# State-space pass: the back rotation's cosine product, the sum and the carry copy move from GpSimd to VectorE

**Profile.** How to read it: one execution, slowest core, us unless ns; L and a number is a source line. 1 busy time by engine, 2 the same in 40 slices (tenths; PEclk the granted TensorE clock), 3 DMA queues, 4 the chain that set the end, 5 groups by cost and what they waited for, 6 DMA issues and landing times.

```text
span 2206.3 us, 29016 instructions
## 1 busy us (share of the span) xinstructions
PE 2153.9 (98%) x11206; PEld 2046.0 (93%) x11206; DVE 1494.6 (68%) x2314; ACT 1052.1 (48%) x1412; POOL 359.3 (16%) x381
## 2 busy tenths in 40 slices
PE   7998999999999999999999999999999999999997
PEld 4555899999999999999999999999999999999996
DVE  8688565868567568985666567566668885664444
ACT  5363532656444465654434555444456464432322
POOL 6223111011221102421100001111002411100001
PEclk9998999999999999999999999999999999999999
DMA  8896433333345345743353333335346633343331
GB/s 254 249 284 185 136 115 115 115 120 119 104 158 179 103 154 184 225 145 124 115 177 120 110 119 117 120 119 176 130 133 165 173 117 107 121 153 119 118 121 61
DMA packets 200552, 317.67 MB, mean 144 GB/s; under 512 B 97184, under 2 KB 131616, under 8 KB 200160
## 3 DMA queue, kind: packets, MB, share of 16 engines
q1 hardware_dynamic: 200288, 315.58, 46.4%
q0 software_dynamic: 128, 0.23, 0.0%
HBM read 287.07 MB, written 29.08 MB: 143 GB/s over the span
## 4 chain that ended last, share of the span: by engine, by line
PE 86%; DVE 7%; ACT 3%; issue 1%; POOL 1%; DMA 1%; SPq 0%; POOLq 0%; DVEq 0%; ACTq 0%
PE acc L1098 26%; PE acc L1100 25%; PE acc L1099 25%; PE acc L1194 5%; DVE w_hl L1313 1%; PE acc L1206 1%; DVE act_hl L1313 1%; POOL tmp L758 1%; DVE x_acc L1313 1%; PE acc L1228 1%; DVE rstd L1439 1%; PE acc L1219 1%; PE acc L1218 1%; DMA zs<-g_dram 1%; ACT act_hl L1067 1%
## 5 line engine op out<-in xcount | busy, mean ns | idle before, releaser
L1098 PE MATMUL acc<-act_hl,w_hl 128*128 128x416 f32 x2448 | 866.7, 354 | 13.0 <-DVE act_hl L1313 6.4
L1099 PE MATMUL acc<-act_hl,w_hl 128*128 128x416 f32 x2448 | 854.3, 349 | 0.0
L1100 PE MATMUL acc<-act_hl,w_hl 128*128 128x416 f32 x2448 | 854.1, 349 | 0.0
L1313 DVE TENSOR_TENSOR w_hl<-w_raw,w_hl 128x1024 fp32r<-128x1024 f32 x416 | 516.2, 1255 | 59.9 <-ACT w_hl L859 59.2
L1098 PEld LDWEIGHTS acc<-act_hl,w_hl 128*128 128x128 f32 x2448 | 460.7, 188 | 23.8 <-DVE act_hl L1313 9.4
L859 ACT ACTIVATE w_hl<-w_raw 128x1024 fp32r<-128x1024 f32 x416 | 431.0, 1051 | 75.1 <-DMA w_raw<-in_w_ffn 61.8
L1099 PEld LDWEIGHTS acc<-act_hl,w_hl 128*128 128x128 f32 x2448 | 461.4, 188 | 2.3 <-issue 1.9
L1100 PEld LDWEIGHTS acc<-act_hl,w_hl 128*128 128x128 f32 x2448 | 460.6, 188 | 1.5
L1313 DVE TENSOR_TENSOR x_acc<-x_acc,acc 128x416 f32<-128x416 f32 x480 | 265.9, 584 | 163.8 <-PE acc L1100 159.9
L758 POOL TENSOR_TENSOR tmp<-tmp 128x416 f32<-128x416 f32 x117 | 150.1, 1283 | 1103.6 <-ACT tmp L870 852.5
L1098 PE MATMUL acc<-ff_hl,w_hl 128*128 128x416 f32 x880 | 312.1, 355 | 3.9 <-issue 2.0
(11 more groups left out here) (200 smaller groups left out, 1838.3 us busy)
## 6 DMA issues: line engine op xcount, KB each, us to landing
w_raw<-in_w_ffn SPq DMA_DIRECT2D x330, 512.0 KB, 3.7
w_raw<-in_w_in SPq DMA_DIRECT2D x60, 512.0 KB, 3.6
w_raw<-in_w_out SPq DMA_DIRECT2D x40, 512.0 KB, 3.3
s5y<-y_dram SPq DMA_DIRECT2D x48, 256.0 KB, 4.6
x_acc<-in_x SPq DMA_DIRECT2D x4, 1664.0 KB, 7.4
out_y<-x_acc SPq DMA_DIRECT2D x8, 832.0 KB, 6.5
s5v<-v_dram SPq DMA_DIRECT2D x48, 128.0 KB, 4.4
w_raw<-in_w_glu SPq DMA_DIRECT2D x10, 512.0 KB, 3.5
```

The costliest lines, as they stand in the source:

```text
L1098: pe.matmul(out, w(0), x(0), start=first, stop=False)
L1099: pe.matmul(out, w(0), x(1), start=False, stop=False)
L1100: return pe.matmul(out, w(1), x(0), start=False, stop=last)
L1313: return v.tensor_tensor(out, x, y, op)
```

**Old kernel.**

- median of three runs: 2207.15 us
- the profiled execution: time, span: 2208.05 us, 2206.3 us
- TensorE busy: 2153.9 us (98%)
- VectorE busy: 1494.6 us (68%)
- ScalarE busy: 1052.1 us (48%)
- GpSimd busy: 359.3 us (16%)
- mean granted TensorE clock: 0.993
- chain that ended last: PE 86%, DVE 7%, ACT 3%, POOL 1%

**Task.**

```python
def _layer(x, conv_buf, lru_h, ssm_re, ssm_im, p):
    h = _rmsnorm(x, p['norm_mix'])
    z = jnp.einsum('btd,de->bte', h, p['w_in'])            # 1024 -> 512 xl, 512 gl, 512 us
    ...
    y_lru = (hl * jax.nn.gelu(gl.astype(jnp.float32))).astype(dt)      # conv, gates, RG-LRU scan
    ys, new_re, new_im = _s5(us, ssm_re, ssm_im, ...)
    g = jax.nn.gelu(ys)
    y_ssm = (g * jax.nn.sigmoid(jnp.einsum('bte,ef->btf', g, p['ssm_w_glu']) + p['ssm_b_glu'])).astype(dt)
    mix = jnp.concatenate([_rmsnorm(y_lru, p['norm_lru_out']), _rmsnorm(y_ssm, p['norm_ssm_out'])], axis=-1)
    x = x + jnp.einsum('bte,ed->btd', mix, p['w_out'])
    h2 = _rmsnorm(x, p['norm_ffn'])
    ff = jax.nn.silu(jnp.einsum('btd,df->btf', h2, p['w_gate'])) * jnp.einsum('btd,df->btf', h2, p['w_up'])
    x = x + jnp.einsum('btf,fd->btd', ff, p['w_down'])     # d_ff = 2816

def _s5(u, h_re, h_im, ...):          # per group: state x = lambda * x + B u, complex
    ...
    _, _, xr, xi = lax.associative_scan(_cplx_combine, (ar, ai, bur, bui), axis=1)
    y = jnp.einsum('ghp,blgp->blgh', cr, xr) - jnp.einsum('ghp,blgp->blgh', ci, xi)
```

**Patch.** VectorE makes the cosine product and the sum behind its sine product, and the carry copy behind the sum. GpSimd's branch for the pass is gone, and so are the semaphores by which the two engines handed over (`w_done`, `p_made`); the queue's table loads wait on `x_made`. TensorE's and ScalarE's programs are the same.

```diff
--- before.py
+++ after.py
@@ -411,7 +411,7 @@
         z_st, u_in = [sem(f"z_st{e}") for e in range(KL)], [sem(f"u_in{e}") for e in range(KL)]
         v_in, y_in, t_in = [[sem(f"{n}_in{i}") for i in range(k)] for n, k in (("v", 3), ("y", 3), ("t", 3))]
         t_wide = [sem(f"t_wide{i}") for i in range(WIDE)]
-        w_done, p_made, x_made, p_done = sem("w_done"), sem("p_made"), sem("x_made"), sem("p_done")
+        x_made, p_done = sem("x_made"), sem("p_done")
         g_st, ys_in = [sem(f"g_st{e}") for e in range(KL)], [sem(f"ys_in{e}") for e in range(KL)]
         g_hi, g_lo, yssm_done = sem("g_hi"), sem("g_lo"), sem("yssm_done")
         nrm, nrm_hi, nrm_lo = sem("nrm"), sem("nrm_hi"), sem("nrm_lo")
@@ -668,7 +668,7 @@
                     gt = gi * GP + j
                     if gi == 0 and j + 3 < GP:
                         if j >= 2:
-                            sp.wait_ge(p_made, j - 1)
+                            sp.wait_ge(x_made, j - 1)
                         if j == 1 or j == 3:
                             for n in range(3):
                                 sp.wait_ge(t_st[n][(j + 3) // 2], 64)
@@ -677,7 +677,7 @@
                         load_t(gt + 2)
                     elif gi and j < GP and gt > GP and gt + 1 < NG * GP:
                         if gt >= GP + 2:
-                            sp.wait_ge(p_made, gt - 1)
+                            sp.wait_ge(x_made, gt - 1)
                         load_t(gt + 1)
                     if j >= 2 and gt + 1 < NG * GP:
                         sp.wait_ge(m_full, USE[("y5", gi, j - 2)] + 1)
@@ -780,27 +780,6 @@
                 elif kind in HALVES and halved("n" + kind[1:-1], b):
                     po.wait_ge(sum_hi, HALVED[("n" + kind[1:-1], b)] + 1)
                     po.tensor_tensor(sum_hl[1][:], tmp[:, 2, :], sum_hl[0][:].bitcast(F32), ALU.subtract).then_inc(sum_lo, 1)
-                elif kind == "s5" and j < GP:
-                    gi, t, s = GRP[b], j, j % 2
-                    gt, n5, w = gi * GP + j, cols5(gi), cols5(gi) + 2
-                    tab, made, turned, states_ = table_of(gt), s5w[w][s], s5p[w], s5x[w][s]
-                    po.wait_ge(w_done, gt + 1)
-                    if gt >= 2:
-                        n = gt - 2
-                        po.wait_ge(m_full, USE[("y5", n // GP, n % GP)] + 1)
-                    po.tensor_tensor(turned[:, 0], made[:, 0], tab[:, 0], ALU.mult).then_inc(p_made, 1)
-                    po.wait_ge(p_made, gt + 1)
-                    k = prompts(gi)
-                    cols = [((0, w), (0, w))] if gi < NG - 1 else \
-                        [((0, k), (0, k)), ((k, n5), (k + 1, w - 1)), ((n5, w), (k, w))]
-                    for (p0, p1), (c0, c1) in cols:
-                        step = 1 if p1 - p0 == c1 - c0 else c1 - c0 - 1
-                        ins = po.tensor_tensor(states_[:, :, p0:p1], turned[:, 0, :, c0:c1:step], made[:, 1, :, c0:c1:step],
-                                               ALU.add)
-                    ins.then_inc(x_made, 1)
-                    po.wait_ge(x_made, gt + 1)
-                    ends = 1 + (gi == NG - 1)
-                    po.tensor_copy(carry5[:, 2 * t:2 * t + 2, 0:ends], states_[:, :, n5:n5 + ends]).then_inc(p_done, 1)
                 elif kind == "ck":
                     po.wait_ge(kj_free, 2 * j + 2)
                     po.wait_ge(bb_done, 1)
@@ -1486,13 +1465,10 @@
                 gt, s = gi * GP + t, t % 2
                 n5, w, k = cols5(gi), cols5(gi) + 2, prompts(gi)
                 tab, prod, into, made = table_of(gt), s5prod[w], s5in[w], s5w[w][s]
+                turned, states_ = s5p[w][:, 0], s5x[w][s]
                 v.wait_ge(table_sem(gt), t_loads(gt))
                 key = ("v5", gi, t)
                 bank = wait_m(v, key)
-                if gt >= 2:
-                    v.wait_ge(x_made, gt - 1)
-                if gt >= GP:
-                    v.wait_ge(p_done, gt - GP + 1)
                 parts = s5_parts(gi)
                 inner = acc[:, bank, 0:2 * n5].rearrange("p (q c) -> p q c", q=2)
 
@@ -1514,7 +1490,19 @@
                 link(v.tensor_tensor_scan(made[:, 0].rearrange("p q c -> p (q c)"), tab[:, 2].rearrange("p q c -> p (q c)"),
                                           into[:].rearrange("p q c -> p (q c)"), 0.0, MUL, ADD))
                 tt(made[0:NP_, 1], made[NP_:P, 0], tab[NP_:P, 1], MUL)
-                tt(made[NP_:P, 1], made[0:NP_, 0], tab[0:NP_, 1], MUL).then_inc(w_done, 1)
+                tt(made[NP_:P, 1], made[0:NP_, 0], tab[0:NP_, 1], MUL)
+                link(tt(turned, made[:, 0], tab[:, 0], MUL))
+                if gt >= 2:
+                    n = gt - 2
+                    v.wait_ge(m_full, USE[("y5", n // GP, n % GP)] + 1)
+                cols = [((0, w), (0, w))] if gi < NG - 1 else [((0, k), (0, k)), ((k, n5), (k + 1, w - 1)), ((n5, w), (k, w))]
+                for (p0, p1), (c0, c1) in cols:
+                    step_ = 1 if p1 - p0 == c1 - c0 else c1 - c0 - 1
+                    ins = tt(states_[:, :, p0:p1], turned[:, :, c0:c1:step_], made[:, 1, :, c0:c1:step_], ADD)
+                ins.then_inc(x_made, 1)
+                v.wait_ge(x_made, gt + 1)
+                ends = 1 + (gi == NG - 1)
+                v.tensor_copy(carry5[:, 2 * t:2 * t + 2, 0:ends], states_[:, :, n5:n5 + ends]).then_inc(p_done, 1)
 
             hidden = []
             for step in STEPS:
```

**Predicted.** The prediction took TensorE to bound the kernel nearly everywhere, with VectorE handing the chain its work in the opening's passes. Sum: 2207 + 5.5 (opening) + 4 (groups 1 and 2) = 2216.5 us; predicted 2216 us, range 2209 to 2227.

**Outcome.** Change in run time: +0.98%.

With the change the kernel takes 2228.60 us (median of four runs, 2227.77 to 2228.89) against 2206.79 us for the kernel before in the same series: 1.0098 of it, 95% interval 1.0086 to 1.0110, so 21.8 us slower. The forecast was 2216 us, 2209 to 2227.

The account below looks back on a forecast made before the run.

Parts of the forecast that it names:

- VectorE's order carries the opening: Opening's state-space passes, about 124 to 181 us: VectorE has hardly any idle time left and hands the chain its work.
- 0.95 us a pass: VectorE's added time per pass: product and sum 0.38 us each, a copy like the 0.16 us carry read, two short waits.
- the opening ends 5.5 us later: The opening's term in the sum: 5.5 us of added time.
- eight pushes: Before TensorE's start at 172.14 us: eight full pushes, 7.6 us; the ninth pass exchanges 2.4 for 0.8; 6.0 us later.
- VectorE's idle 2.4 us near 182 us absorb two passes: Opening, near 182 us: VectorE's 2.4 us of idle time take up the added time of the next two passes.
- push and shorten about equally: Opening's last passes: the time each adds to VectorE's order and its shorter tail about cancel.
- the later two groups cost 2 us each: Groups 1 and 2, after the opening: 2 us added on each, put as an estimate.
- Busy TensorE, little slack: Groups 1 and 2: TensorE is busy, VectorE already at 82.43 of 100 and 107.14 of 125 us; some 15 more each.
- the shorter tail might turn it into a gain, about 2202 us: Opening: TensorE's queued products absorb VectorE's backlog, waits for GpSimd's sum, 5.9 us, go; chance of faster 0.06.

**Why the prediction was wrong in size, and what was right.**

The main cause: the change makes each of the 48 passes 0.8 to 0.9 us longer on VectorE, in the three stretches where VectorE has almost no idle time left, and TensorE, which sets the time, then waits there for what VectorE makes late. The number that shows it: the whole change costs 21.8 us (2228.60 us); with about 1.06 us of other work left out of each pass (the forward rotation's sine product and subtraction), so that a pass is about as long as before, the same change takes 2200.40 us, 7.4 us less than the kernel before in that series. Everything else that the change brings was in that run too (GpSimd's absence, the tables' later release, VectorE's waits on its own results), so these do not cost the 21.8 us. The other way round, with nothing taken from GpSimd and VectorE making the same three operations a second time, the kernel took 2250.01 us: VectorE's added time is enough by itself. How much of the 7.4 us the change gives is open: the pass was 0.14 us shorter than before, which makes up to 2.2 us by an estimate, and its front was shorter.

- *That VectorE's order carries the opening, and 0.95 us a pass.* Right. Starts of two passes in a row lie 3.97 us apart (168.25 and 172.22 us) where they were 3.08 (163.46 and 166.54): 0.89 us. The tail, from the end of VectorE's sine product to TensorE's start, is 0.85 us, forecast at 0.8.
- *That the opening ends 5.5 us later.* Too low; 8.2 us, and 8.0 us with the change made in the opening alone. The forecast first had TensorE's start behind nine passes 6.0 us later, from eight pushes of 0.95 us less 1.6 us of shorter tail. It came 4.0 us later: the eight pushes, 7.1 us at 0.89 each, left VectorE only 5.6 us late, since its other operations got shorter with GpSimd gone (near 130 us a copy from 0.50 to 0.17 us and an operation just behind it from 0.91 to 0.65). That VectorE's idle 2.4 us near 182 us absorb two passes held: VectorE was 7.5 us late ahead of them and 4.8 us behind them, and the pause was gone. The step that failed is the last, that the passes behind it push and shorten about equally. Two passes on, VectorE was 7.8 us late: 0.9 us for each pass, and two operations near 190 us took 0.73 and 1.06 us instead of 0.38 each. And TensorE did not wait there for the sum, whose tail is shorter, but for an operation behind the pass that reads a product bank (`kept`), and that one takes the whole push. Before the change, VectorE and then TensorE:

```profile
183.97 1.15 DVE L1313 TENSOR_TENSOR s5prod<-acc,s5t_wide 128x208 f32<-128x208 f32 x3 [2.42 <-issue]
...
190.24 0.59 DVE L1313 TENSOR_TENSOR kept<-acc,rstd 128x416 f32<-128x416 f32 x1
...
192.54 0.47 PE L1218 MATMUL acc<-u_wide,s5y 128*128 128x104 f32 x2 [0.40 <-POOL s5x L798]
```

  and after it:

```profile
188.77 1.14 DVE L1292 TENSOR_TENSOR s5prod<-acc,s5t_wide 128x208 f32<-128x208 f32 x3
...
198.07 0.59 DVE L1292 TENSOR_TENSOR kept<-acc,rstd 128x416 f32<-128x416 f32 x1 [0.20 <-issue]
...
198.81 0.73 PE L1197 MATMUL acc<-u_wide,s5y 128*128 128x104 f32 x2 [3.49 <-DVE kept L1292]
```

  TensorE's start came 6.3 us late after a wait of 3.49 us, and its granted clock was 0.74 from 192 to 205 us where it had been 1.00. That the opening costs 8 us is itself loose: in one more execution with the same opening it was 11.8 us.
- *That the later two groups cost 2 us each.* This is the term that failed most: 10.2 and 4.5 us. "Busy TensorE, little slack" was right, but the estimate spread the lateness thin. It collects: in 836 to 855 us VectorE goes through three passes and all else without a pause, and TensorE's wait at its end grows from 0.96 to 2.81 us. A wait of 3.48 us is new at 958.94 us, and one of 0.90 us became 3.29. The first ends with a half of the weights, the other two 0.10 us after a half of the FFN's activations, all made on VectorE behind the passes.
- *What the estimate left out: the clock behind a long wait.* TensorE's timeline after the change, behind the wait of 2.81 us and some 5 us later:

```profile
857.00 0.55 PE L1077 MATMUL acc<-act_hl,w_hl 128*128 128x416 f32 x1
857.34 0.55 PE L1078 MATMUL acc<-act_hl,w_hl 128*128 128x416 f32 x1
...
861.75 0.35 PE L1077 MATMUL acc<-act_hl,w_hl 128*128 128x416 f32 x1
861.94 0.35 PE L1078 MATMUL acc<-act_hl,w_hl 128*128 128x416 f32 x1
```

  Products start 0.34 to 0.35 us apart, later 0.19: the lower and the upper level of the clock, 1.2 and 2.4 GHz. From 856.65 to 859.77 nine products took 3.1 us instead of 1.7, so 1.4 us go on top of the wait; behind the two other waits it is 1.3 us (959.43 to 962.20, eight products) and 1.9 us (1746.48 to 1750.64, twelve). Waits of 9.6 us and 4.6 us of slow clock, less the 1.9 us that the kernel before had waited ahead of the same products, make 12.3 of the two groups' 14.7 us; of the rest, waits of 0.33 and 0.70 us that the kernel before did not have make 1.0 us. The Trainium skill, "TensorE: Matmul & The Clock Gate" (Part 1, "What's actually happening"), gives these two levels, 1.2 and 2.4 GHz; the spacing agrees. Behind short waits the clock fell in some executions and not in others: a wait of 1.90 us near 680 us was followed by nine slow products in the kernel before and by none after the change, and with the change in the opening alone slow products came behind a wait of 0.90 us. So a single profile can be 1.5 us off at each such place.
- *That the shorter tail might turn it into a gain, about 2202 us.* Not here, but with the pass kept about as long as before the kernel did get 7.4 us faster.

The cost isn't proportional to the time added. With the product alone on VectorE (0.41 us a pass, GpSimd keeping sum and copy) the kernel took 2209.59 us, which is not told from no change; with sum and copy alone on VectorE and GpSimd out (0.54 us) 2215.09 us, 0.29% slower; with all three (0.9 us) 2228.60. At 0.54 us a pass the wait that is 2.81 us with the whole change was 1.87 us, and no slow clock came behind it. Putting the late weight half ahead of the pass brought 2224.79 us, 16.8 us above the kernel before in its series instead of 21.8: the wait that had ended with that half went, and the two that end with the half of the activations, which stayed behind the pass, were still there. So place in VectorE's order is a part of the cost; how much would be left with both halves moved is not shown.

**What to carry to other kernels.**

Look at the idle time of the engine that is to take work over in the very stretch, and in its order, not at its share of the span: 68% busy hid stretches with no pause for 20 us and more. Where the added time lies ahead of something that the bounding engine waits for, lateness adds up over the stretch, and behind each of the long waits here the clock fell, for 1.3 to 1.9 us more. Ask what the bounding engine waits for: a shorter tail helps only where that is the result itself, and not an operation that stands behind it. Before giving up a helper engine, look for work to take out of the receiving engine's stretch: with a pass about as long as before, the same move was a gain.

**What the runs showed of the hardware that I had not expected.**

VectorE and GpSimd slow each other in some operations. VectorE's scan and the product behind it in the kernel before, with GpSimd's operations at the same time (two timelines, VectorE then GpSimd):

```profile
837.77 1.35 DVE L1473 TENSOR_TENSOR_SCAN tmp<-tmp,lru_st 128x416 f32<-128x416 f32 x1
...
839.22 0.78 DVE L1313 TENSOR_TENSOR y_lru<-y_lru,tmp 128x416 f32<-128x416 f32 x1
```

```profile
837.19 1.05 POOL L791 TENSOR_TENSOR s5p<-s5w,s5t 128x212 f32<-128x212 f32 x1 [1.55 <-DVE s5w L1313]
838.31 1.24 POOL L798 TENSOR_TENSOR s5x<-s5p,s5w 128x212 f32<-128x212 f32 x1
```

and the same two VectorE operations after the change, GpSimd idle:

```profile
845.56 1.08 DVE L1452 TENSOR_TENSOR_SCAN tmp<-tmp,lru_st 128x416 f32<-128x416 f32 x1
...
846.75 0.58 DVE L1292 TENSOR_TENSOR y_lru<-y_lru,tmp 128x416 f32<-128x416 f32 x1
```

The scan loses 0.27 us and the product 0.20 us to GpSimd, and GpSimd's own product takes 1451 ns at the median in the later passes against 634 ns in the opening, so what it meets on VectorE matters. The new operations take about 46 us in all (their groups in the profile after: 12.1, 6.1, 6.1, 5.4, 4.3, 4.1, 2.7, 2.6 and 2.5 us; 43 us where overlaps count once), but VectorE's busy time rose by 29.1 us: some 14 to 17 us came back from operations that GpSimd no longer slows. With GpSimd left at work and VectorE repeating its operations, the same 2490 VectorE instructions were busy for 23.4 us longer. The Trainium skill, "SBUF — State Buffer" (section "Who interferes with whom"), says that a VectorE instruction with two inputs in SBUF and a GpSimd instruction that reads SBUF hold each other up; these rows agree. So the operations that left GpSimd cost VectorE less than their own length here.
